# Expert stage of a mixture-of-experts layer: tokens held in the TensorE array, weights moving, blocks of up to 128 rows

### What is the reference?

```python
scores = jax.nn.sigmoid((t @ w_router).astype(jnp.float32))
sel = scores + router_bias.astype(jnp.float32)
group_score = jnp.sum(lax.top_k(sel.reshape(n_tok, 8, 8), 2)[0], axis=-1)
best_group = jnp.argmax(group_score, axis=-1)
in_group = (jnp.arange(64) // 8)[None, :] == best_group[:, None]
_, idx = lax.top_k(jnp.where(in_group, sel, MASK_VALUE), 2)
wts = jnp.take_along_axis(scores, idx, axis=-1)
wts = wts / jnp.sum(wts, axis=-1, keepdims=True)
...
# pairs sorted by expert into padded blocks; xb: the rows of one block (., 1024), e: its expert
hid = jax.nn.silu(xb @ w_gate[e]) * (xb @ w_up[e])      # w_gate, w_up: (1024, 256)
return hid @ w_down[e]                                   # w_down: (256, 1024)
...
out = zeros.at[row_tok].add(ys * row_w)
```

### What was edited?

A block may have 128 rows of one expert instead of 96. In gate and up the turned tokens (128x128) are now held in the array, and gate and up weights side by side (512 columns) stream through it: 8 matmuls of 512 columns instead of 32 of 96 columns. The hidden values come out with the tokens in the partitions, so they are turned by two more transposes on TensorE and one more copy on ScalarE, behind the two copies of the next block's rows. Down is as before, with 128 token columns held instead of 96, and its two halves are signalled apart. Padding rows get an index past the last token, so the gather skips them. SyncE no longer waits for the first gather between the first expert's weights and those of the next three. The count of blocks per expert comes from one rounding instead of a row of comparisons.

```diff
-BLK = 96
+BLK = P
 MAX_BLOCKS = N_EXP + (2 * T - N_EXP) // BLK
-E_SLOTS = 4
-N_BLK = -(-MAX_BLOCKS // E_SLOTS) * E_SLOTS
-MIN_BLOCKS = -(-2 * T // BLK)
 AHEAD = 4
+N_BLK = -(-MAX_BLOCKS // AHEAD) * AHEAD
+MIN_BLOCKS = 2 * T // P
...
+        e_act, e_hid = (place("late", F_EXP) for _ in range(2))
+        hidT = place("late", F_EXP).rearrange("p (j t) -> p j t", j=2)
...
+        GU_BANK = (bank[2], bank[3])
...
             def expert_weights(b, s, first):
                 e = sp.value_load(blk_exp[0:1, bass.ds(b, 1)], min_val=0, max_val=N_EXP - 1)
                 if not first:
-                    sp.wait_ge(gu_done, 2 * b - 2 * (E_SLOTS - 1))
+                    sp.wait_ge(gu_done, b - (AHEAD - 1))
                 for half, w in enumerate((w_expert_gate, w_expert_up)):
                     sp.dma_start(w_wide[s][:, half],
                                  w[0][bass.ds(e, 1)].rearrange("a (p k) f -> (a p) k f", k=KD)).then_inc(e_loaded[s], 16)
                 if not first:
-                    sp.wait_ge(down_done, b - (E_SLOTS - 1))
+                    sp.wait_ge(down_done, 2 * b - 2 * (AHEAD - 1))
                 sp.dma_start(w_down[s], w_expert_down[0][bass.ds(e, 1)].rearrange("a (p j) d -> (a p) j d", j=2))\
                   .then_inc(down_loaded[s], 16)
 
-            for s in range(E_SLOTS):
+            for s in range(AHEAD):
                 expert_weights(s, s, True)
-                if s == 0:
-                    sp.wait_ge(xg_loaded[0], 16)
-            with sp.Fori(1, N_BLK // E_SLOTS) as it:
-                for s in range(E_SLOTS):
-                    b = E_SLOTS * it + s
+            with sp.Fori(1, N_BLK // AHEAD) as it:
+                for s in range(AHEAD):
+                    b = AHEAD * it + s
...
+            def gather(q, s, n):
+
+                pool.tensor_copy(blk_tok[s][:], row_list[:, bass.ds(q, 1)]).then_inc(ids_ready, 1)
                 pool.wait_ge(ids_ready, n + 1)
                 pool.sem_inc(passed)
-                pool.indirect_dma_start(out=xg[s][0:BLK, :], out_offset=None, in_=h2_dram,
-                                        in_offset=bass.IndirectOffsetOnAxis(ap=blk_tok[s][:], axis=0)).then_inc(xg_loaded[s], 16)
-
-            def scatter(b, s, n):
-
-                pool.wait_ge(y_ready, 2 * b + 2)
-                pool.tensor_copy(blk_dst[s][:], blk_list[:, bass.ds(b + LIST_BLK, 1)]).then_inc(ids_ready, 1)
+                pool.indirect_dma_start(out=xg[s], out_offset=None, in_=h2_dram,
+                                        in_offset=bass.IndirectOffsetOnAxis(ap=blk_tok[s][:], axis=0),
+                                        bounds_check=T - 1, oob_is_err=False).then_inc(xg_loaded[s], 16)
...
+            def turn_rows(q, s, first=False):
+
+                pe.wait_ge(xg_loaded[s], 4 * (q - s) + 16)
                 if not first:
-                    pe.wait_ge(xgT_ready, b)
+                    pe.wait_ge(xgT_ready, q)
                 pe.sem_inc(passed)
                 half = KD // 2
                 for k in range(KD):
-                    mm = pe.transpose(bank[k // half][:, BLK * (k % half):BLK * (k % half) + BLK], xg[s][0:BLK, :].rearrange("p (q k) -> p k q", k=KD)[:, k, :],
-                                      ident[0:BLK, 0:BLK])
+                    mm = pe.transpose(bank[k // half][:, P * (k % half):P * (k % half) + P], xg[s].rearrange("p (q k) -> p k q", k=KD)[:, k, :],
+                                      ident[:])
                 mm.then_inc(xg_turned, 1)
 
-            def expert(b, s):
-                pe.wait_ge(e_loaded[s], 8 * (b - s) + 32)
-                pe.wait_ge(xgT_ready, b + 1)
-
-                gate, up = bank[2 + s % 2], UP_BANK[s % 2]
-                for m in range(4):
-                    for k in range(KD):
-                        mm = pe.matmul((gate, up)[m // 2][:, BLK * (m % 2):BLK * (m % 2) + BLK], w_wide[s][:, m // 2, k, m % 2:F_EXP:2], xgT[s % 2][:, k, :],
-                                       start=(k == 0), stop=(k == KD - 1))
-                    if m % 2:
-                        mm.then_inc(gu_done, 1)
-                turn_rows(b + 1, (s + 1) % AHEAD)
-                pe.wait_ge(down_loaded[s], 4 * (b - s) + 16)
-                pe.wait_ge(hid_ready, b + 1)
-                if not (isinstance(b, int) and b == 0):
-                    pe.wait_ge(y_ready, 2 * b)
+            def expert(q, s):
+
+                pe.wait_ge(e_loaded[s], 8 * (q - s) + 32)
+                pe.wait_ge(xgT_ready, q + 1)
+
+                for k in range(KD):
+                    mm = pe.matmul(GU_BANK[s % 2][:], xgT[s % 2][:, k, :], w_wide[s][:, :, k, :], start=(k == 0), stop=(k == KD - 1))
+                mm.then_inc(gu_done, 1)
+                turn_rows(q + 1, (s + 1) % AHEAD)
+                pe.wait_ge(hid_ready, q + 1)
+                for j in range(2):
+                    mm = pe.transpose(proj_ps[0][:, P * j:P * j + P], e_hid[:, j:F_EXP:2], ident[:])
+                mm.then_inc(hid_turned, 1)
+                pe.wait_ge(down_loaded[s], 4 * (q - s) + 16)
+                pe.wait_ge(hidT_ready, q + 1)
+                if not (isinstance(q, int) and q == 0):
+                    pe.wait_ge(y_ready, 2 * q)
                 for half in range(2):
                     for j in range(2):
-                        mm = pe.matmul((bank[5], proj_ps[0])[half][0:BLK, :], e_hid[:, j, :],
-                                       w_down[s][:, j, 512 * half:512 * half + 512], start=(j == 0), stop=(j == 1))
-                mm.then_inc(down_done, 1)
-
-            assert AHEAD == E_SLOTS
+                        mm = pe.matmul(bank[4 + half][:], hidT[:, j, :], w_down[s][:, j, 512 * half:512 * half + 512],
+                                       start=(j == 0), stop=(j == 1))
+                    mm.then_inc(down_done, 1)
...
-            def rows_out(b, s):
-                act.wait_ge(xg_turned, b + 1)
+            def rows_out(q, s):
+                act.wait_ge(xg_turned, q + 1)
                 for half in range(2):
-                    copy = act.activation(xgT[s][:, 4 * half:4 * half + 4, :], bank[half][:, 0:4 * BLK].rearrange("p (k t) -> p k t", k=4), ACT.Copy)
+                    copy = act.activation(xgT[s][:, 4 * half:4 * half + 4, :], bank[half][:].rearrange("p (k t) -> p k t", k=4), ACT.Copy)
                 copy.then_inc(xgT_ready, 1)
 
-            def expert_act(b, s):
-                act.wait_ge(gu_done, 2 * b + 1)
-                act.activation(e_act, bank[2 + s % 2][:, 0:2 * BLK].rearrange("p (j t) -> p j t", j=2), ACT.Silu).then_inc(gu_act, 1)
-                rows_out(b + 1, 1 - s)
+            def expert_act(q, s):
+                act.wait_ge(gu_done, q + 1)
+                act.activation(e_act, GU_BANK[s][:, 0:F_EXP], ACT.Silu).then_inc(gu_act, 1)
+                rows_out(q + 1, 1 - s)
+                act.wait_ge(hid_turned, q + 1)
+                act.activation(hidT, proj_ps[0][:, 0:F_EXP].rearrange("p (j t) -> p j t", j=2), ACT.Copy).then_inc(hidT_ready, 1)
...
+            ROUND = 12582912.0
+
             dve.wait_ge(ranked, 1)
-            for j in range(-(-T // BLK)):
-                for step, dst, cnt in ((d.free, nbc[:, 0:1], bank[5][0:N_EXP, 0:1]), (d, n_blk_e[:], bank[4][:, 0:N_EXP])):
-                    if j == 0:
-                        step(dve.tensor_scalar(dst, cnt, 0.0, None, ALU.is_gt))
-                    else:
-                        step(dve.scalar_tensor_tensor(dst, cnt, float(BLK * j), dst, ALU.is_gt, ALU.add),
-                             nbc_ready if j == -(-T // BLK) - 1 else None)
+            up_to = (BLK - 1.0) / BLK - 0.5 + 0.5 / BLK
+            d.free(dve.tensor_scalar(nbc[:, 0:1], bank[5][0:N_EXP, 0:1], 1.0 / BLK, up_to, ALU.mult, ALU.add))
+            d(dve.tensor_scalar(n_blk_e[:], bank[4][:, 0:N_EXP], 1.0 / BLK, up_to, ALU.mult, ALU.add))
+            d(dve.tensor_scalar(nbc[:, 0:1], nbc[:, 0:1], ROUND, ROUND, ALU.add, ALU.subtract), nbc_ready)
+            d(dve.tensor_scalar(n_blk_e[:], n_blk_e[:], ROUND, ROUND, ALU.add, ALU.subtract))
...
+            d(dve.tensor_scalar(n_blk_e[:], n_blk_e[:], float(BLK), None, ALU.mult))
             ranks = bank[3][:, 0:NT * N_EXP].rearrange("p (i e) -> p i e", i=NT)
+            d(dve.tensor_tensor(at_row, ranks, over(n_blk_e[:], NT), ALU.add))
             for s in range(2):
-                d.free(dve.tensor_tensor(picked[:], hot[s], ranks, ALU.mult))
-                d(dve.tensor_tensor(rank[:], hot[s], over(n_blk_e[:], NT), ALU.mult))
-                d.free(dve.tensor_reduce(row_of[:, s, :], picked[:], AX_X, ALU.add))
-                d(dve.tensor_reduce(blk_of[:, s, :], rank[:], AX_X, ALU.add))
+                d(dve.tensor_tensor(picked[:], hot[s], at_row, ALU.mult))
+                d(dve.tensor_reduce(row_of[:, s, :], picked[:], AX_X, ALU.add))
...
+            d(dve.tensor_scalar(blk_of[:], row_of[:], 1.0 / P, 0.5 / P - 0.5, ALU.mult, ALU.add))
```

(130 more changed lines are left out.)

### What did one profiled run look like?

One profiled execution on the slowest core, in us unless ns is written; L12 is line 12 of the kernel. 1 busy time (PEld: TensorE's weight loads), 2 busy tenths in 40 slices (PEclk: granted clock), 3 DMA queues, 4 the chain that ended last, 5 costly groups with the idle time before them and its releaser, 6 DMA issues.

```text
span 1865.8 us, 19339 instructions
## 1 busy us (share of the span) xinstructions
PE 1677.5 (90%) x7279; PEld 1052.0 (56%) x7279; DVE 554.9 (30%) x949; ACT 327.4 (18%) x647; POOL 244.6 (13%) x258
## 2 busy tenths in 40 slices
PE   2998896875799999999999999994899999999992
PEld 2454443432446655444646564543788888888881
DVE  6026446346446744020101411136011111111114
ACT  2013112221343322021202110111111110111111
POOL 2005333116000000000000000000211111111110
PEclk8998988787799999999999999996899999999996
DMA  8022223202221212121212213200999888888833
GB/s 316 24 90 90 90 90 136 90 14 77 68 67 34 69 34 91 45 90 45 90 45 69 69 60 120 98 23 32 336 380 362 303 304 313 320 303 298 310 139 148
DMA packets 93156, 265.05 MB, mean 142 GB/s; under 512 B 9376, under 2 KB 35216, under 8 KB 76592
## 3 DMA queue, kind: packets, MB, share of 16 engines
q1 hardware_dynamic: 82192, 239.45, 35.5%
q0 software_dynamic: 10336, 22.79, 3.9%
q10 hardware_dynamic: 576, 2.10, 0.3%
HBM read 255.87 MB, written 21.15 MB: 148 GB/s over the span
## 4 chain that ended last, share of the span: by engine, by line
PE 84%; DVE 11%; ACT 3%; issue 1%; DMA 1%; SPq 0%; DVEq 0%; POOL 0%; POOLq 0%; ACTq 0%
PE proj_ps L713 15%; PE bank L1031 13%; PE proj_ps L730 12%; PE proj_ps L710 9%; PE proj_ps L735 6%; PE proj_ps L1031 4%; PE bank L1042 4%; PE proj_ps L1042 4%; PE bank L981 3%; PE bank L860 2%; PE bank L1020 2%; DVE arena L1332 1%; DVE arena L1300 1%; DVE small L1427 1%; PE bank L906 1%
## 5 line engine op out<-in xcount | busy, mean ns | idle before, releaser
L713 PE MATMUL proj_ps<-hT,w_ring 128*128 128x512 f32 x736 | 332.4, 612 | 0.4 <-ACT arena L1078 0.4
L713 PEld LDWEIGHTS proj_ps<-hT,w_ring 128*128 128x128 f32 x736 | 144.0, 198 | 181.5 <-issue 180.1
L730 PE MATMUL proj_ps<-hT,w_ring 128*128 128x512 f32 x512 | 227.2, 597 | 0.9 <-DVE branchT L1580 0.9
L710 PE MATMUL proj_ps<-w_ring,hT 128*128 128x512 f32 x448 | 203.0, 613 | 5.6 <-DMA w_ring<-in_w_in 4.2
L730 PEld LDWEIGHTS proj_ps<-hT,w_ring 128*128 128x128 f32 x512 | 96.4, 191 | 117.0 <-issue 114.1
L710 PEld LDWEIGHTS proj_ps<-w_ring,hT 128*128 128x128 f32 x448 | 102.9, 232 | 104.2 <-issue 82.9
L1031 PEld LDWEIGHTS bank<-arena,w_ring 128*128 128x128 f32 x1056 | 130.2, 199 | 11.8 <-issue 11.8
L1031 PE MATMUL bank<-arena,w_ring 128*128 128x96 f32 x1056 | 129.7, 284 | 1.1 <-ACT arena L1245 1.1
L735 PE MATMUL proj_ps<-branchT,w_ring 128*128 128x512 f32 x256 | 115.1, 592 | 0.0
L1078 ACT ACTIVATE arena<-proj_ps 128x512 f32<-128x512 f32 x70 | 41.4, 592 | 356.3 <-PE proj_ps L713 216.6
L595 POOL TENSOR_TENSOR w_ring<-w_ring,c_act 128x4096 f32<-128x4096 f32 x7 | 49.7, 7094 | 322.2 <-issue 177.9
(11 more groups left out here) (390 smaller groups left out, 1981.9 us busy)
## 6 DMA issues: line engine op xcount, KB each, us to landing
w_ring<-in_w_in SPq DMA_DIRECT2D x18, 2048.0 KB, 7.7
w_ring<-in_w_expert_gate SPq DMA_DIRECT2D x22, 1024.0 KB, 6.3
w_ring<-in_w_expert_up SPq DMA_DIRECT2D x22, 1024.0 KB, 8.3
arena<-in_w_expert_down SPq DMA_DIRECT2D x22, 1024.0 KB, 8.9
branchT<-in_w_expert_down SPq DMA_DIRECT2D x21, 1024.0 KB, 8.2
w_ring<-in_w_ada SPq DMA_DIRECT2D x9, 2048.0 KB, 12.6
w_ring<-in_w_in SPq DMA_DIRECT2D x16, 1024.0 KB, 5.3
hT<-in_w_expert_gate SPq DMA_DIRECT2D x11, 1024.0 KB, 5.6
```

Of the source, the lines that this page charges most:

```text
L710: mm = pe.matmul(ps[:], tokens_of(hT[:, k, :], TOKEN_MAJOR[name], m), w[:, k, :], start=(k == 0), stop=(k == KD - 1))
L713: mm = pe.matmul(ps[:], w[:, k, P * m:P * m + P], hT[:, k, :], start=(k == 0), stop=(k == KD - 1))
L730: mm = pe.matmul(proj_ps[0][:], g_slot[slot][:, k, c0:c0 + P], hT[:, k, :], start=(k == 0), stop=(k == KD - 1))
```

### What were the times without the change?

| | before |
|---|---|
| median of 3 runs | 1871.38 us (1865.78 to 1872.52) |
| span of the profiled execution, and its own time | 1865.8 us |
| TensorE (PE) busy, share of the span | 1677.5 us, 90% |
| VectorE (DVE), ScalarE (ACT), GpSimd (POOL) busy | 554.9, 327.4, 244.6 us |
| chain that ended last: share on PE, on DVE, on ACT | 84%, 11%, 3% |
| DMA in 1310 to 1800 us | 154.54 MB, mean 315 GB/s |
| 1230 to 1260 us, before the router: PE busy, granted clock | 30.00 us, 1.00 |
| 1260 to 1290 us: PE busy, granted clock | 19.14 us, 0.79 |
| 1290 to 1310 us, choice and lists: PE, DVE busy, granted clock | 6.40, 15.32 us, 0.50 |
| 1310 to 1330 us, start of the expert stage: PE busy, granted clock | 13.25 us, 0.71 |

### What did the forecast say?

TensorE was taken to bound the expert stage; +47 us for longer blocks, -2 planning, -13 for one saved block and +2 first gather sum to +34, about 1905 us, range 1870 to 1930, chance of slower 0.81.

### What happened to the run time?

Slower: a run takes 2.2% more time than it did.

| | before | after |
|---|---|---|
| median of 4 runs | 1870.84 us (1865.78 to 1872.52) | 1911.05 us (1907.88 to 1912.87) |
| ratio, 95% interval | | 1.0218 [1.0198, 1.0237]: 40 us slower |
| span of the profiled execution | 1865.8 us | 1911.0 us |
| PE busy, share of the span | 1677.5 us, 90% | 1674.3 us, 88% |
| blocks | 43 | 42 |

A forecast was written before the change was run, and what follows sets the result against it.

The forecast's parts named there:

- TensorE sets the pace, so skipped padding rows buy nothing: Expert stage: TensorE busy for all of 150 us, DMA with 14% to spare, so not gathering padding rows gains nothing.
- Gate and up cost 6.88 instead of 7.50 us: Gate and up of each block: 16 instructions of 512 columns at 0.43 us, only 0.6 us less.
- Down waits 2.6 us from the end of gate and up instead of 0.88: Before down: transposes 1.05, to ScalarE 0.1, row copies 1.08, hidden copy 0.35, back 0.05; period 12.9 us, +47 us over 43 blocks.
- The array's own work, put at 11.37 us and 0.25 for the hidden transposes: TensorE's work per block: gate and up 6.88, row transposes about 1.05, down 3.44 us, plus two new hidden transposes.
- One block less: Block count: one expert with 97 to 128 rows assumed to need one block instead of two, -13 us.
- Shorter planning, -2 us: Planning of the blocks: the shorter version saves about 2 us.
- The first gather, +2 us: First gather of the expert stage: it meets more weight traffic, costing 2 us.
- A lower clock in the new gaps: TensorE's new gaps of about 1.3 us a block might lower its clock, as at 0.79 before the router; unsized.
- The way to the other side, five blocks fewer: Block count: 43 blocks of 11.82 us become 38 of 12.9, 18 us less, near 1852 us; chance of faster overall 0.12.

### Why was the prediction right: down waits for a turn and a copy that nothing covers?

**The cause.** The change made the kernel 40 us slower (1911.05 against 1870.84 us, ratio 1.0218 [1.0198, 1.0237]) because the down matmuls of a block now wait, with TensorE idle, for a chain that nothing covers: row transposes, two row copies on ScalarE, then the copy of the turned hidden values in the same queue, then down. In the trace this is 1.09 us of idle TensorE before down in each block, 45.5 us in all. Three runs show that the chain is the cause, and how it divides. With the hidden copy moved to VectorE, where it starts at once, the wait fell to 0.71 us and the time to 1893.69 us: the place behind the two row copies is 0.38 us a block. With all of the work kept and down put one block later in TensorE's order, the wait vanished, a block took 11.41 us instead of 13.09, and the kernel took 1850.14 us, a ratio of 0.9896 [0.9877, 0.9915] to the kernel before: the whole uncovered chain is 1.68 us a block. With the turn left out altogether, which gives wrong results, a block took 11.57 us, so the work of turning is not the cost. The 128-row blocks and the new layout together are thus a gain; the order around them turned it into a loss.

**TensorE sets the pace, so skipped padding rows buy nothing: borne out, but the skipping was not tried alone.** TensorE was busy in 150.00 of 150 us before. After the change the DMA carried less (259 instead of 311 GB/s) and the kernel was slower; with down one block later it carried 299 GB/s and TensorE was again busy in 150.00 of 150 us.

**Gate and up cost 6.88 instead of 7.50 us: right.** The trace has 6.87 us for 16 instructions of 512 columns. In the old layout 64 pairs of a 128-column weight load and a short matmul took 7.50 us with 96 streamed columns and 7.53 us with 128: each pair takes 0.117 us, whether it streams 96 columns or 128. The Trainium skill (TensorE: Matmul & The Clock Gate, LDWEIGHTS) puts the cost of loading the held operand at its number of columns and not its rows. The traces agree: down's weight loads took 0.16 us each with 96 held columns and 0.19 with 128, at 128 rows both times, and the row transposes' loads, of 128 columns both times, took no longer with 128 rows (0.19 us) than with 96 (0.21 us). At 512 streamed columns an instruction takes 0.43 us and its load 0.19 beside it, so the loads are covered, and that is all there was to win: 0.6 us a block.

**Down waits 2.6 us from the end of gate and up instead of 0.88: right, sized 0.1 us low.** It was 2.69 us. The row transposes took 1.05 us to the end of the last one, as put down; the step to ScalarE 0.03 us instead of 0.1; the hidden copy could start 0.97 us after the first row copy and not only 1.08; it took 0.39 us instead of 0.35; and from its end to the first down matmul it was 0.25 us and not 0.05. The step back to TensorE is thus the term that was sized too low. Another 0.09 us a block came between down and the next gate and up, 3.53 instead of 3.44. The block was put at 12.9 us and is 13.09; these 0.2 us, 42 times, are 8 us, more than the miss of 6 us between 1905 and 1911. The Trainium skill (TensorE: Matmul & The Clock Gate, PE-mode transpose) says that a transpose on TensorE goes to PSUM and needs a copy by VectorE behind it. In the traces ScalarE makes this copy in 0.39 us and VectorE in 0.42 us. The copy itself was priced nearly right; most of what the chain cost is that TensorE has nothing to do beside it.

**The array's own work, put at 11.37 us and 0.25 for the hidden transposes: 0.2 us too high.** Where all of it is covered, the block takes 11.41 us: the row transposes of 128 rows then take 0.88 us from their first start to down, as those of 96 rows did, and not 1.05, and the hidden ones 0.23.

**One block less: right, but it needed none of the new layout.** There are 42 blocks. The kernel before with only the block size raised to 128 rows has 42 too, at 11.92 us each, and takes 1858.78 us (ratio 0.9952 [0.9936, 0.9969]). So of the 18 us by which the changed kernel with down one block later beats the kernel before, 9 come with the block size alone.

**Shorter planning, -2 us: right.** From the first count to GpSimd's first copy of indices it is 13.9 us instead of 16.7, so -2.8 us.

**The first gather, +2 us: right in sign, too small.** From that copy to the first transpose it is 8.63 us instead of 5.02, so +3.6 us. The weights of four experts are in the queues ahead of it now, where only those of one were before; that they hold it up is argued from the traces. The number of rows is not the main part: with 128 gathered rows in the kernel before, where SyncE still waits for the first gather, it is 5.65 us. SyncE's wait put back in the changed kernel was not tried, nor was a gather that does not skip padding rows.

**A lower clock in the new gaps: did not happen.** The granted clock is 1.00, its level of 2.4 GHz, with a gap of 1.09 us in each block of 13.09 us.

**The way to the other side, five blocks fewer: did not happen.** One fell away. (Its 18 us less than 1871 us are 1853 us, not the 1852 that the prediction gives.)

By the sum: a block's gate and up became 0.63 us shorter, the stretch from its first row transpose to down 1.81 us longer, and that from down to the next gate and up 0.09 us longer, +1.27 us. For 42 blocks, and with one block of 11.82 us less, this gives +41.5 us; from the first gate and up to the last down the trace has +40.8 us. The number of saved blocks, one, was the prediction's assumption ("I take one such block") and not worked out from the data; that part of the hit is luck.

### What carries over to other kernels?

When an operand is turned on TensorE inside a loop, count the whole hop (product, transpose, copy, semaphore), and ask first what TensorE does meanwhile, then behind what the copy stands in its queue; here 0.23 us of new array work cost 1.5 us a block with nothing beside it (13.09 against 11.57 us without the turn), of which the queue was 0.38. If TensorE has independent work, put it between the transpose and the matmul that needs the result, by running that matmul one iteration later; here this turned a loss of 2.2% into a gain of 1.0%. Before a layout is changed for the sake of a bigger block, try the bigger block in the old layout: where a weight load goes with every matmul, more streamed columns may be free, as 128 instead of 96 were here (7.53 against 7.50 us).

### What did the runs show of the hardware that was not expected?

Skipped rows did not make the gather's instruction on GpSimd shorter: the mean of one was 1041 ns with up to 128 rows of which most are skipped, and 936 ns with 96 rows all gathered. The bytes of the software queue in the stage, gathers and scatters together, fell from 21.26 to 8.18 MB, but its packets rose from 9406 to 11952. The gathers landed sooner, in 3.1 instead of 5.1 us by the median.

The part of the program ahead of the expert stage, the same in all kernels, ended up to 6 us apart in the profiled launches: the count of blocks was there at 1294.97 us in one and 1301.15 us in another. A difference of a few us between two spans is therefore first looked for there.
